# Expert weights of a 32-expert MoE as 2 MB whole matrices in nine 16 KB places, and w1 whole ahead of the other pair's w2

### What does this kernel compute?

```python
def expert_block(args):
    tok, gte, e = args
    xb = x_pad[tok]
    hb = jax.nn.silu(xb @ w1[e]) * (xb @ w3[e])      # w1, w3: 1024 x 512
    return (hb @ w2[e]) * gte[:, None].astype(x2.dtype)   # w2: 512 x 1024
...
y = jnp.zeros((n + 1, d), x2.dtype).at[slot_tok].add(y_slots.reshape(n_slots, d))
```

### What does the change do?

Nine places of 16 KB take the room of 18 slots of 8 KB. Row 8p+k of w1 and w3 (4p+k of w2) now lies in partition p, so that a whole matrix is 16 KB in a row for each partition, in memory and in SBUF, and one transfer of 2 MB; a half matrix is 8 KB of those 16. Pairs 0 and 1 and the last pair's U and Y stay halves (`HALVED`, keys are pair and matrix), two experts' same halves to a place; pair 1's Y is whole, and so is the last pair's G. A place is loaded again once all that it held is used. Both halves of G come before the Y of the pair before. The first combines of a pair move behind the first half of the next U, the second ones into the middle of its second half, and ScalarE and VectorE follow that order.

```diff
-    E_SLOTS = [R_RAW + 24 * KB, R_A, R_A + 8 * KB, R_RAW + 32 * KB, R_RAW + 40 * KB, R_B, R_B + 8 * KB, R_RAW, R_RAW + 8 * KB,
-               R_RAW + 16 * KB, R_W, R_W + 8 * KB, R_W + 16 * KB, R_W + 24 * KB, R_B + 16 * KB, R_B + 24 * KB,
-               R_A + 16 * KB, R_A + 24 * KB]
+    E_SLOTS = [R_A, R_RAW + 32 * KB, R_B, R_RAW, R_RAW + 16 * KB, R_W, R_W + 16 * KB, R_B + 16 * KB, R_A + 16 * KB]
     NS = len(E_SLOTS)
-    eraw = [at(f"eraw{s}", [P, WCH], f32, a) for s, a in enumerate(E_SLOTS)]
+    eraw = [at(f"eraw{s}", [P, 2 * WCH], f32, a) for s, a in enumerate(E_SLOTS)]
...
-        for q, c in ((p, 0), (p - 1, 4), (p - 1, 5), (p, 1), (p, 2), (p, 3)):
+        for q, c in ((p, 0), (p, 1), (p - 1, 4), (p - 1, 5), (p, 2), (p, 3)):
...
-    W_SLOT = [n % NS for n in range(len(SEQ_W))]
+    HALVED = [(0, 0), (0, 1), (0, 2), (1, 0), (1, 1), (NPAIR - 1, 1), (NPAIR - 1, 2)]
+    LOADS, PLACE, LAST_OF = [], {}, {}
+    took = [0]
+
+    def take_place(parts):
+
+        slot = took[0] % NS
+        took[0] += 1
+        for e, c, n, start in parts:
+            free_at = max([LAST_OF.get((slot, start + WCH * i), 0) for i in range(n)])
+            LOADS.append((slot, start, e, c, n, free_at))
+        upto = 16 * sum(load[0] == slot for load in LOADS)
+        for e, c, n, start in parts:
+            for i in range(n):
+                PLACE[e, c + i] = slot, start + WCH * i, upto
+        last = max(W_AT[e, c + n - 1] for e, c, n, _ in parts)
+        for i in (0, 1):
+            LAST_OF[slot, WCH * i] = last + 1
+
+    for e, c in SEQ_W:
+        if e % 2 or c % 2:
+            continue
+        if (e // 2, c // 2) in HALVED:
+            for half in (0, 1):
+                take_place([(e, c + half, 1, 0), (e + 1, c + half, 1, WCH)])
+        else:
+            for m in (0, 1):
+                take_place([(e + m, c, 2, 0)])
...
-    w1v = w1[0].rearrange("e (c p k) n -> e c p k n", c=2, k=4)
+    w1v = w1[0].rearrange("e (p k) n -> e p k n", k=8)
...
-        return slice(4 * P * (kk // 4) + kk % 4, 4 * P * (kk // 4 + 1), 4)
+        return slice(kk, D, 8)
...
-            for n in range(NS, len(SEQ_W)):
-                sp.wait_ge(e_wused, n - NS + 1)
+            for n in range(2 * NS, len(LOADS)):
+                sp.wait_ge(e_wused, LOADS[n][-1])
                 load_expert(n)
...
                     up(p, 0, (0, 1))
                     turn_hidden(p - 1)
                     up(p, 0, (2, 3))
+                    up(p, 1)
                     down(p - 1, 4)
                     down(p - 1, 5)
...
-                up(p, 1)
-                if p:
-                    combine_half(p - 1, 0)
...
                 up(p, 2)
+                if p:
+                    combine_half(p - 1, 0)
+                up(p, 3, (0, 1))
                 if 0 < p < NPAIR - 1:
                     combine_half(p - 1, 1)
-                up(p, 3)
+                up(p, 3, (2, 3))
```

More of the change, by code:

```diff
@@ L565, in build, with expert_src, place_view @@
     LAST_BANK = [6, 3, 1, 2, 0, 7, 4, 5]
-    w1v = w1[0].rearrange("e (c p k) n -> e c p k n", c=2, k=4)
-    w3v = w3[0].rearrange("e (c p k) n -> e c p k n", c=2, k=4)
-    w2v = w2[0].rearrange("e (c p k) n -> e c p k n", c=2, k=2)
-    def expert_src(e, c):
+    w1v = w1[0].rearrange("e (p k) n -> e p k n", k=8)
+    w3v = w3[0].rearrange("e (p k) n -> e p k n", k=8)
+    w2v = w2[0].rearrange("e (p k) n -> e p k n", k=4)
+    def expert_src(e, c, n):
         v = (w1v, w3v, w2v)[c // 2]
+        rows = 4 if c < 4 else 2
+        k = slice(rows * (c % 2), rows * (c % 2 + n))
         if isinstance(e, int):
-            return v[e, c % 2]
-        return v[bass.ds(e, 1), c % 2].rearrange("e p k n -> (e p) k n")
+            return v[e, :, k]
+        return v[bass.ds(e, 1), :, k].rearrange("e p k n -> (e p) k n")
     def row_tile(kk):
-        return slice(4 * P * (kk // 4) + kk % 4, 4 * P * (kk // 4 + 1), 4)
+        return slice(kk, D, 8)
     def hidden_tile(ff):
[L584 to L591, removed]
+        return slice(ff, DE, 4)
+    def place_view(slot, start, c, n):
+        return eraw[slot][:, start:start + WCH * n].rearrange("p (k n) -> p k n", n=512 if c < 4 else D)
     block = nc.Block()
@@ L616, in load_expert, with load_place @@
             def load_expert(n):
-                e, c = SEQ_W[n]
-                sp.dma_start(chunk_view(W_SLOT[n], c), expert_src(e, c)).then_inc(e_loaded[W_SLOT[n]], 16)
+                slot, start, e, c, halves, _ = LOADS[n]
+                sp.dma_start(place_view(slot, start, c, halves), expert_src(e, c, halves)).then_inc(e_loaded[slot], 16)
+            def load_place(slot):
+                for n in range(2 * slot, 2 * slot + 2):
+                    assert LOADS[n][0] == slot
+                    load_expert(n)
             for s in steps:
@@ L629, in _ @@
                     sp.dma_start(rt[:, NG:NG + NE], b_router[0, :].partition_broadcast(P)).then_inc(gain_loaded, 16)
-                    for n in range(3, 7):
-                        load_expert(n)
+                    for n in (1, 2):
+                        load_place(n)
                 elif s[0] == "split":
@@ L638, in _ @@
                         load_chunk(s[1] + RING - 1)
[L639 to L643, removed]
                 elif s == ("cscore", H_X - 1):
@@ L647, in _ @@
                     sp.wait_ge(bank_full[b], n + 1)
[L648 to L653, removed]
+                    load_place(0)
+            for n, places in ((3, (0, 1)), (4, (2,))):
+                sp.wait_ge(w_lo, [c for c in range(NCH) if c % RING in places][-1] + 1)
+                load_place(n)
             b, n = use["tm", CH_CO[1], TT - 1]
             sp.wait_ge(bank_full[b], n + 1)
-            for n in range(7 + RING, NS - 2):
-                load_expert(n)
+            for n in range(5, NS - 1):
+                load_place(n)
             sp.wait_ge(xf_stored, 16 * TT)
-            for n in range(NS - 2, NS):
-                load_expert(n)
-            for n in range(NS, len(SEQ_W)):
-                sp.wait_ge(e_wused, n - NS + 1)
+            load_place(NS - 1)
+            for n in range(2 * NS, len(LOADS)):
+                sp.wait_ge(e_wused, LOADS[n][-1])
                 load_expert(n)
@@ L674, in _ @@
                     for c in range(6):
-                        sp.dma_start(chunk_view(c, c), expert_src(e, c)).then_inc(over_loaded, 16)
+                        sp.dma_start(place_view(c // 2, WCH * (c % 2), c, 1), expert_src(e, c, 1)).then_inc(over_loaded, 16)
             for t in range(TT):
@@ L1003, in _ @@
                     hidden(p - 1)
-                    output(p - 1)
                 act.wait_ge(e_wused, both_used(p, 1))
@@ L1008, in _ @@
                 act.activation(sg[:, :], ps[1][:, :], ACT.Sigmoid).then_inc(sg_done, 1)
+                if p:
+                    output(p - 1)
                 if p == 0:
@@ L1421, in body @@
             def body(p):
-                if p:
-                    rest(p - 1)
                 dve.wait_ge(sg_done, p + 1)
@@ L1427, in body @@
                 if p:
-                    add_half(p - 1, 0)
+                    rest(p - 1)
                 if p + 1 < NPAIR:
                     rows_kept(p + 1)
-                    if p:
+                if p:
+                    add_half(p - 1, 0)
+                    if p + 1 < NPAIR:
                         add_half(p - 1, 1)
@@ L1794, in up @@
             def up(p, c, ks=range(4)):
-                at_ = [W_AT[2 * p + m, c] for m in (0, 1)]
-                for n_ in at_:
-                    pe.wait_ge(*loaded(n_))
+                at_ = [PLACE[2 * p + m, c] for m in (0, 1)]
+                for slot, _, upto in at_:
+                    pe.wait_ge(e_loaded[slot], upto)
                 for k in ks:
                     kk = 4 * (c % 2) + k
-                    for m, n_ in enumerate(at_):
+                    for m, (slot, first, _) in enumerate(at_):
                         rows = slice(BLK * m, BLK * m + BLK)
-                        ins = pe.matmul(ps[1 + c // 2][rows, :], XT[p % 2][:, kk, rows], eraw[W_SLOT[n_]][:, 512 * k:512 * k + 512],
+                        ins = pe.matmul(ps[1 + c // 2][rows, :], XT[p % 2][:, kk, rows], eraw[slot][:, first + 512 * k:first + 512 * k + 512],
                                         start=(kk == 0), stop=(kk == KT - 1))
@@ L1825, in down @@
                     ff = 2 * (c - 4) + f
-                    for m, n_ in enumerate(at_):
+                    for m, (slot, first, _) in enumerate(at_):
                         rows = slice(BLK * m, BLK * m + BLK)
                         ins = pe.matmul(ps[4 + n][rows, :], HT[:, ff, rows],
-                                        eraw[W_SLOT[n_]][:, D * f + 512 * n:D * f + 512 * n + 512],
+                                        eraw[slot][:, first + D * f + 512 * n:first + D * f + 512 * n + 512],
                                         start=(ff == 0), stop=(ff == 3))
@@ L1860, in body @@
```

(11 more changed lines are left out.)

### What does the profiler show before the change?

How to read it: one execution, slowest core, us unless ns; L and a number is a source line. 1 busy time by engine, 2 the same in 40 slices (tenths; PEclk the granted TensorE clock), 3 DMA queues, 4 the chain that set the end, 5 groups by cost and what they waited for, 6 DMA issues and landing times.

```text
span 1096.9 us, 12376 instructions
## 1 busy us (share of the span) xinstructions
PE 1003.5 (91%) x4817; PEld 637.1 (58%) x4817; DVE 507.6 (46%) x917; ACT 318.1 (29%) x588; POOL 38.0 (3%) x58
## 2 busy tenths in 40 slices
PE   4999989999999999999998599999999888989883
PEld 3777866677878879787777244444443333333332
DVE  5235799979436544523326533333332323333325
ACT  6332356565553334533313111111111100001113
POOL 1000000000000000000000110000000000000000
PEclk9999999999999999999998699999999999999997
DMA  6522212111232434512286599999999999999992
GB/s 188 163 78 77 91 63 77 39 39 43 74 115 77 154 117 152 192 39 77 77 307 257 222 415 420 420 421 421 420 419 421 419 421 419 421 420 421 420 415 93
DMA packets 75725, 261.22 MB, mean 238 GB/s; under 512 B 12513, under 2 KB 40210, under 8 KB 51090
## 3 DMA queue, kind: packets, MB, share of 16 engines
q1 hardware_dynamic: 71250, 248.61, 58.0%
q0 software_dynamic: 3104, 7.35, 1.9%
q10 hardware_dynamic: 1312, 4.46, 1.1%
HBM read 260.12 MB, written 4.19 MB: 241 GB/s over the span
## 4 chain that ended last, share of the span: by engine, by line
PE 71%; DMA 14%; DVE 9%; issue 3%; ACT 2%; SPq 1%; DVEq 0%; ACTq 0%; POOLq 0%
PE ps L1802 15%; DMA eraw<-in_w 13%; PE ps L1540 12%; PE ps L1542 11%; PE ps L1541 11%; PE ps L1828 7%; PE ps L1839 2%; PE ps L1840 2%; PE ps L1702 2%; PE ps L1731 1%; PE ps L1753 1%; PE ps L1681 1%; PE ps L1789 1%; DVE nmax L1184 1%; DVE wlo L1129 1%
## 5 line engine op out<-in xcount | busy, mean ns | idle before, releaser
L1802 PE MATMUL ps<-eraw,XT 128*64 128x512 f32 x1024 | 236.2, 604 | 13.1 <-DMA eraw<-in_w 12.3
L1129 DVE TENSOR_TENSOR wlo<-raw,whi 128x2048 fp32r<-128x2048 f32 (+2 forms) x43 | 95.9, 2230 | 139.0 <-ACT whi L840 138.9
L1802 PEld LDWEIGHTS ps<-eraw,XT 128*64 128x64 f32 x1024 | 71.1, 138 | 145.9 <-issue 140.9
L1828 PE MATMUL ps<-eraw,HT 128*64 128x512 f32 x512 | 114.7, 594 | 13.0 <-issue 12.1
L1540 PE MATMUL ps<-xT_hi,whi 128*128 128x512 f32 (+1 forms) x256 | 105.1, 410 | 0.0
L1542 PE MATMUL ps<-xT_hi,wlo 128*128 128x512 f32 (+1 forms) x256 | 100.7, 394 | 0.0
L1541 PE MATMUL ps<-xT_lo,whi 128*128 128x512 f32 (+1 forms) x256 | 100.7, 394 | 0.0
L1415 DVE TENSOR_TENSOR h<-ps,h 128x512 f32<-128x512 f32 x128 | 79.2, 681 | 41.6 <-PE ps L1840 41.6
L840 ACT ACTIVATE whi<-raw 128x2048 fp32r<-128x2048 f32 (+2 forms) x43 | 80.1, 1862 | 56.5 <-PE ps L1542 54.1
L1407 DVE TENSOR_TENSOR Yl<-ps,Yh 128x512 fp32r<-128x512 f32 x32 | 22.1, 691 | 158.4 <-ACT Yh L998 158.4
L1828 PEld LDWEIGHTS ps<-eraw,HT 128*64 128x64 f32 x512 | 38.7, 137 | 86.8 <-issue 86.8
(11 more groups left out here) (301 smaller groups left out, 1548.3 us busy)
## 6 DMA issues: line engine op xcount, KB each, us to landing
eraw<-in_w SPq DMA_DIRECT2D x192, 1024.0 KB, 26.9
raw<-in_w_in SPq DMA_DIRECT2D x9, 1024.0 KB, 5.3
raw<-in_w_gate SPq DMA_DIRECT2D x8, 1024.0 KB, 5.7
raw<-in_w_ckv SPq DMA_DIRECT2D x8, 1024.0 KB, 5.7
raw<-in_w_out SPq DMA_DIRECT2D x4, 1024.0 KB, 5.1
raw<-in_w_cq SPq DMA_DIRECT2D x4, 1024.0 KB, 5.1
raw<-in_w_co SPq DMA_DIRECT2D x4, 1024.0 KB, 5.0
xrow<-in_x ACTq DMA_DIRECT2D x4, 512.0 KB, 5.1
```

The source lines that it names most:

```text
L1129: dve.tensor_tensor(wlo[n % 2][:, 0:w], raw[n % RING][:, 0:w], whi[n % 2][:, 0:w].bitcast(f32), ALU.subtract).then_inc(w_lo, 1)
L1802: ins = pe.matmul(ps[1 + c // 2][rows, :], XT[p % 2][:, kk, rows], eraw[W_SLOT[n_]][:, 512 * k:512 * k + 512], start=(kk == 0), stop=(kk = ...
L1828: ins = pe.matmul(ps[4 + n][rows, :], HT[:, ff, rows], eraw[W_SLOT[n_]][:, D * f + 512 * n:D * f + 512 * n + 512], start=(ff == 0), stop=( ...
```

### How long did it take before?

| what | value |
|---|---|
| median of 3 runs | 1102.49 us (1099.93 to 1103.22) |
| the profiled execution's own time | 1098.64 us |
| its span | 1096.9 us |
| TensorE busy | 1003.5 us (91%) |
| VectorE busy | 507.6 us (46%) |
| ScalarE busy | 318.1 us (29%) |
| granted TensorE clock, mean of the span | 0.976 |
| expert loads (`eraw<-in_w`) | 192 of 1024.0 KB, 26.9 us from issue to landing in the median |
| first expert load issued, last one | 398.6 us, 1045.9 us |
| experts' matmuls | 617.9 to 1077.2 us |

### What was expected?

The prediction took the DMA engines, not TensorE, to bound the kernel where the change acts. From 1102.5 us it took 6.5 us off for longer packets and added 1 us for the start: 1097 us, range 1088 to 1107 us.

### What happened to the run time?

Run time stayed within half a per cent, down by 0.3%.

The changed kernel takes 1096.08 us in the median of 17 executions, against 1099.44 us for the kernel before, measured in turn with it. The ratio is 0.997, with a 95% interval of 0.9959 to 0.9981: it is faster by 0.3%, some 3.3 us (2 to 4.5 us). One of the 17 executions of the kernel before took 1707 us; the ratio leaves it out.

A forecast was written before the change was run, and what follows sets the result against it.

The forecast's parts named there:

- two of its classes: Whole kernel: faster by over 0.3% has a chance of 0.57, within 0.3% 0.25, slower by over 0.3% 0.18.
- the DMA engines set the time and TensorE only follows: From 650 us to the last load: a pair's loads take 30.0 us at 420 GB/s, TensorE needs 26.76 us.
- the 409 us that the whole matrices take: Expert loads: whole matrices are 164 MiB of the 192, taking 409 us at 420 GB/s.
- A line through early and late packets: Queue 1, packets before and after 600 us: about 16 ns per packet beside its bytes, giving up to 10 us.
- 2.6%: Whole-matrix loads: 16 KB packets in place of 8 KB save 8 ns of 313.
- The cut to 6 or 7 us: Gain from longer packets: 6 to 7 us taken of up to 10, as early packets ran in another mix.
- One microsecond was taken for the start: From 620 to 650 us the queue was not full; whole matrices give room back 2 MB at a time, costing 1 us.
- The tail stays: the last U and Y are halves as before: End of the kernel: the tail was to stay unchanged, with no term for it in the sum.
- off the path: Order of G and Y, moved combines and transposes' strides: TensorE's work, said not to count in the time.
- the way to a slower kernel: Pairs 1 to 4: packets unchanged and coarser places let the queue run dry, some 1.5 us each, ending about 1108 us.

### Why was the prediction right in its direction and missed parts of its sum?

**The forecast time and the forecast gain.** 1097 us was forecast and 1096.08 us measured, closer than the working deserves. The sum started from 1102.5 us, the median of three executions of the kernel before; 17 executions measured beside the changed kernel gave 1099.44 us. The forecast gain was 5.5 us, the measured one 3.3 us, and the two errors nearly cancelled. The measured 0.3% (0.19 to 0.41%) lies on the line between two of its classes, faster by over 0.3% (0.57) and within 0.3% (0.25).

**The cause of the gain.** The kernel is faster since each expert matrix, now 16 KB in a row for each partition, goes as 16 KB packets, and the DMA engines, busy without a break from 650 us on, then move 427 GB/s in place of 420. With the same 2 MB transfers, places and order but 8 KB packets, the kernel took 1101.62 us at 420 GB/s, 0.24% slower than the kernel before (1098.71 us, measured in turn with it). The packets are thus worth 5.9 us, give or take 1.6 us, and all else that the change brings costs 2.6 us. The measured 3.3 us is what is left.

**What binds.** It was said that the DMA engines set the time and TensorE only follows. For the stream that held: when the rate rose by 1.5%, the 409 us that the whole matrices take were due to shrink by 6.1 us, and 5.9 us were measured. Behind the last loads it did not hold: in the profiled executions the last weights land 8.4 us sooner (1064.4 us against 1072.8), and 26.7 us of work follow them where it was 24.1.

**The size of a packet's own cost.** A line through early and late packets gave 16 ns beside the bytes, up to 10 us in all, and 6 to 7 us were taken. The traces show 14 ns. The line was nearly right, but 2.6% was too much: half of 14 ns is 2.2% of the time for 8 KB (315 to 308.5 ns), and as these packets filled 98.0% of the engines' time and no longer 98.7%, the rate rose by 1.5%. The cut to 6 or 7 us was a guess that came out close to the measured 5.9 us.

**What stands against it.** One microsecond was taken for the start, where whole matrices give room back more coarsely; 2.6 us were measured for the whole rest. This term was mis-sized, and its place was wrong: from 650 to 700 us the engines were busy at 426 GB/s after and at 420 GB/s with 8 KB packets. The cost lies at the end: 2.5 us more pass between the last landing and the end of the kernel with whole matrices in 8 KB packets than before (26.6 against 24.1 us). The step "The tail stays: the last U and Y are halves as before" failed. The last loads do land sooner (DMA share 0.62 from 1050 to 1070 us where it was 0.98), but TensorE gets the last pair but one's U only when both whole matrices, 4 MB, are there. From then on it has 39.2 us without a wait for a load up to the last Y, and that work and not the last load sets when this Y begins; its last weights land at 1064.4 us, 0.2 us after it has begun with its first half. With that U, the Y after it and the last pair's G as halves too, the last wait moved to 12.8 us before the last Y and the kernel took 1093.58 us, 0.26% or 2.9 us less, though this size is uncertain by some 2 us; its trace shows 1.9 us less behind the last landing (24.8 us). With 8 KB packets, whole matrices cost 1.1 us against halves (1101.62 us, ratio 1.0024, against 1100.42 us, ratio 1.0014), which is within the noise of the two, and 1.7 us behind the last landing.

**The order of the work.** It was held to be off the path. As the kernel stands it is not: with the order of before but the loads of the change, the kernel took 1103.91 us in spite of its 426 GB/s. The engines moved only 390 GB/s from 650 to 700 us, which is 4.2 us of the stream, and 30.1 us passed behind the last landing, against 26.7 us in the changed kernel. TensorE waited for weights at Y and nowhere else, 24.3 us in all against 19.7 us. Even with all matrices as halves, the old order against these loads took 1103.98 us. G whole ahead of Y is what lets loads of 2 MB pay. The queue running dry in the first pairs, named as the way to a slower kernel, is real and is what the new order avoids.

**What stays open.** With every matrix as halves in the new order the kernel took 1100.42 us, 0.14% (0.04 to 0.24%) or 1.5 us more than the kernel before, which took 1098.71 us beside it. In its trace 0.8 us of that lies behind the last landing. In the last pair four combines, 2 us of TensorE, now stand between the two halves of U, where they stood ahead of both; so the second half begins 0.8 us after it has landed, where in the kernel before it began 0.1 us after. The rest goes with a last load that lands 1.1 us later (1073.9 against 1072.8 us), and with a first matmul of the experts that comes 0.9 us later (618.74 against 617.86 us). Whether the new places, rows or first loads cause that later start, or it is the scatter of single executions, no run tells.

### What carries over to other kernels?

Where the DMA engines are busy without a break, count the packets: a layout that makes each partition's run longer (here by giving a partition eight rows in a row, which the other operand's strided reads absorb) is worth its share of the fixed time, and larger transfers alone were worth nothing (2 MB in place of 1 MB, both with 8 KB packets: 420 GB/s). Larger transfers also postpone the first use to the landing of the whole. Halve them not only at the very end but as far back as the engine that uses them would otherwise work to the end without a wait, and keep loads in the order of their use.

### What did the runs show of the hardware?

- A packet of 8 KB took 315 ns and one of 16 KB 617 ns, which is 14 ns each beside the bytes. Half as many packets raised the rate from 420 to 427 GB/s. The Trainium skill ("DMA: Bandwidth & Descriptors", "Why small descriptors are slow (HBM only)") tells of a fixed overhead per packet. The traces agree in kind; whether these 14 ns are that overhead, no run shows.
- With each whole matrix cut in two transfers of 64 partitions, of 16 KB packets, the engines showed a share of 1.01 and moved 217 GB/s, half of the 427, each packet taking 1220 ns in place of 617. The Trainium skill ("DMA: Bandwidth & Descriptors", "The descriptor swizzle") has partitions 0 to 63 written through the even ports and 64 to 127 through the odd ones. That would explain the half if each transfer of 64 partitions reaches 8 of the 16 ports and the two follow one another. No trace here shows ports. A busy share of 1.01 thus doesn't say that the engines move all that they can.
- The 17 executions of the changed kernel scatter by 6.6 us, mostly along with the granted clock: 1092.3 us at a mean of 0.978 and 1098.9 us at 0.971. A single profile of each kernel overstated this gain, 5.7 us for 3.3 us.
